# Remainders and transposes in another order; final norm by quarters in front of a branch

**Profiler page.** How to read it: one execution, slowest core, us unless ns; L and a number is a source line. 1 busy time by engine, 2 the same in 40 slices (tenths; PEclk the granted TensorE clock), 3 DMA queues, 4 the chain that set the end, 5 groups by cost and what they waited for, 6 DMA issues and landing times. The chain is left out here.

```text
span 1551.9 us, 18642 instructions
## 1 busy us (share of the span) xinstructions
PE 1480.4 (95%) x7651; PEld 1239.7 (80%) x7651; DVE 1176.8 (76%) x1071; ACT 978.8 (63%) x847; POOL 8.0 (1%) x12
## 2 busy tenths in 40 slices
PE   4988999998999899999999999999999999999995
PEld 4776788887988688888888888888888888888884
DVE  4566455445766698889888889889889889888983
ACT  4445544435346487777677777777677778677772
POOL 1000000000000000000000000000000000000000
PEclk9999999999999999999999999999999999999998
DMA  9332365553334399999999999999999999999971
GB/s 314 109 136 82 98 224 176 188 192 129 139 136 141 117 356 389 341 375 359 334 378 362 342 354 372 339 357 364 349 359 372 338 352 377 359 333 369 366 274 43
DMA packets 149150, 430.46 MB, mean 277 GB/s; under 512 B 9865, under 2 KB 32698, under 8 KB 149050
## 3 DMA queue, kind: packets, MB, share of 16 engines
q1 hardware_dynamic: 146128, 426.80, 75.4%
q10 hardware_dynamic: 2930, 2.39, 0.5%
HBM read 428.11 MB, written 1.05 MB: 277 GB/s over the span
## 5 line engine op out<-in xcount | busy, mean ns | idle before, releaser
L1886 DVE TENSOR_TENSOR hi_lo_e<-raw,hi_lo_e 128x2048 fp32r<-128x2048 f32 x168 | 383.0, 2289 | 93.8 <-ACT hi_lo_e L1387 92.9
L1886 DVE TENSOR_TENSOR hi_lo<-raw,hi_lo 128x2048 fp32r<-128x2048 f32 x168 | 381.1, 2286 | 27.9 <-ACT hi_lo L1387 27.8
L1387 ACT ACTIVATE hi_lo_e<-raw 128x2048 fp32r<-128x2048 f32 x168 | 321.9, 1918 | 115.8 <-PE work L523 67.6
L1387 ACT ACTIVATE hi_lo<-raw 128x2048 fp32r<-128x2048 f32 x168 | 321.9, 1918 | 95.1 <-PE work L523 62.9
L521 PE MATMUL work<-hi_lo,xt 128*128 128x512 f32 x776 | 307.9, 397 | 1.4 <-ACT A L1181 1.0
L523 PE MATMUL work<-hi_lo,xt 128*128 128x512 f32 x776 | 302.9, 390 | 0.0
L522 PE MATMUL work<-hi_lo,xt 128*128 128x512 f32 x776 | 302.6, 390 | 0.0
L344 DVE TENSOR_TENSOR hi_lo<-raw,hi_lo 128x2048 fp32r<-128x2048 f32 x69 | 157.7, 2290 | 123.5 <-ACT hi_lo L338 123.4
L338 ACT ACTIVATE hi_lo<-raw 128x2048 fp32r<-128x2048 f32 x69 | 131.5, 1911 | 86.3 <-PE acc L523 49.7
L521 PEld LDWEIGHTS work<-hi_lo,xt 128*128 128x128 f32 x776 | 145.9, 188 | 31.0 <-ACT A L1181 1.3
L523 PEld LDWEIGHTS work<-hi_lo,xt 128*128 128x128 f32 x776 | 145.7, 188 | 30.7
(11 more groups left out here) (277 smaller groups left out, 1835.6 us busy)
## 6 DMA issues: line engine op xcount, KB each, us to landing
raw<-in_w_gate_moe SPq DMA_DIRECT2D x112, 1024.0 KB, 6.6
raw<-in_w_up_moe SPq DMA_DIRECT2D x112, 1024.0 KB, 7.2
raw<-in_w_down_moe SPq DMA_DIRECT2D x112, 1024.0 KB, 7.1
raw<-in_w_in_c SPq DMA_DIRECT2D x32, 512.0 KB, 4.4
raw<-in_w_in_ab SPq DMA_DIRECT2D x24, 512.0 KB, 9.0
raw<-in_w_gate_ffn SPq DMA_DIRECT2D x22, 512.0 KB, 3.7
raw<-in_w_up_ffn SPq DMA_DIRECT2D x22, 512.0 KB, 4.8
raw<-in_w_down_ffn SPq DMA_DIRECT2D x22, 512.0 KB, 4.2
```

Of the source, the lines that this page charges most:

```text
L1387: nc.scalar.activation(ring_slot(c)[0], raw[:, raw_slot(c), :], ACT.Copy).then_inc(sem("split_hi"), 1)
L1886: nc.vector.tensor_tensor(low_, raw[:, raw_slot(c), :], high_.bitcast(F32), ALU.subtract).then_inc(sem("split_lo"), 1)
```

**Starting point.**

| | before |
|---|---|
| median of 3 runs | 1554.28 us |
| profiled execution | 1553.76 us, span 1551.9 us |
| granted TensorE clock, mean | 0.988 |
| TensorE matmul busy | 1480.4 us (95%) |
| VectorE busy | 1176.8 us (76%) |
| ScalarE busy | 978.8 us (63%) |
| read from memory | 428.11 MB |

**Computes.**

```python
def _rmsnorm(x, gain):
    y = x * rsqrt(mean(x * x, -1) + 1e-6)
    return y * gain

# layer 0: x += attention(rmsnorm(x)) @ w_out_ab
#          x += (silu(h @ w_gate) * (h @ w_up)) @ w_down      h = rmsnorm(x), inner width 2816
# layer 1: x += hgrn2(rmsnorm(x)) @ w_out_c                   8 heads, gated linear recurrence
#          x += sum over the 2 chosen of 8 experts of
#               gate[e] * ((silu(h @ w_gate[e]) * (h @ w_up[e])) @ w_down[e])   inner width 3584
return _rmsnorm(x, norm_final)
```

**Modification.** Ahead of the experts, the order of work changes in four places: the last products of the dense block and the residual sums against one remainder (`low("c", C_ORDER[0], 1)`), the second transposes of the recurrence's output (into `out_rows`), the second transposes inside the router product (at step 2 in place of 4, with a wait for each pair in place of one for all), and the product with the gain (`gained(1)`, behind the routing). One remainder and `gates_of(1)` move one step later in the recurrence. Behind the experts, the final norm moves in front of the branch: ScalarE squares `X` by quarters behind each addition, the table of Sqrt is loaded ahead of it, the gain is loaded while the last expert runs, token tile 0 is multiplied with the gain by VectorE and scaled by ScalarE, tile 1 is done in one instruction for each half by VectorE, and four stores of 128 x 512 write the result.

```diff
@@ -432,6 +432,11 @@
+        GAIN_SLOT = (N0 + NE * PER_EXPERT - RAW) % RAW
+        final_gain = raw[:, GAIN_SLOT, 0:D]
+        scrap = raw[:, (GAIN_SLOT + 1) % RAW, :].rearrange("p (q n) -> p q n", q=4)
+        scaled_out = raw[:, (GAIN_SLOT + 2) % RAW, :].rearrange("p (t n) -> p t n", t=T)
...
         done_at = {}
@@ -600,6 +605,10 @@
                             last.then_inc(sem("acc_full"), 1)
+                        if half == 0 and c == 1 and t == 0:
+                            pe.wait_ge(sem("hgrn_ready"), 2)
+                            transposed_part(XN, "hgrn_out", range(KD // 4, KD // 2))
+                            rest.extend(("hgrn_out", j) for j in range(KD // 4, KD // 2))
                         if half == c == 1 and t == 0:
@@ -623,11 +632,11 @@
                 for k in range(KD):
-                    if k == KD // 2 and rows:
+                    if k == 2 and rows:
                         pe.wait_ge(sem("acc_free"), 12)
                         transposed_part(X, rows, range(KD // 4, KD // 2))
-                        for j in range(KD // 4, KD // 2):
-                            evacuated(pe, (rows, j))
+                    if k >= KD // 2 and k % 2 == 0 and rows:
+                        evacuated(pe, (rows, k // 2))
                     for m in range(2):
@@ -764,12 +773,10 @@
             last_two = FG - 2, FG - 1
-            down_steps(last_two[0], [(0, 0), (1, 0)])
+            down_steps(last_two[0], [(0, 0)])
             hidden_rows(FG - 1)
-            down_steps(last_two[0], [(0, 1)])
-            down_steps(last_two[1], [(0, 0), (1, 0)])
-            down_steps(last_two[0], [(1, 1)])
-            down_steps(last_two[1], [(0, 1)])
+            down_steps(last_two[0], [(1, 0), (0, 1), (1, 1)])
+            down_steps(last_two[1], [(0, 0), (1, 0), (0, 1)])
             pe.wait_ge(sem("acc_free"), 6)
@@ -874,9 +881,6 @@
             out_rows("oc", 0, 4)
-            pe.wait_ge(sem("hgrn_ready"), 2)
-            transposed_part(XN, "hgrn_out", range(KD // 4, KD // 2))
-            rest.extend(("hgrn_out", j) for j in range(KD // 4, KD // 2))
             out_rows("oc", 1, 4)
@@ -1043,6 +1047,10 @@
             def items(p):
+                if p:
+                    sp.wait_ge(sem("tile0_ready"), 2 * p)
+                    sp.wait_ge(sem("tile1_ready"), 2 * p)
...
                 def item(i, e, first, last):
@@ -1064,12 +1072,19 @@
                 item(NE * p + NE - 1, NE - 1, False, True)
+                sp.wait_ge(sem("split_lo"), N0 + NE * PER_EXPERT * (p + 1) - RAW + 1)
+                sp.dma_start(final_gain, norm_final.rearrange("(a n) -> a n", a=1).partition_broadcast(P)).then_inc(sem("final_in"), 16)
+                if p:
+                    sp.wait_ge(sem("tile0_ready"), 2 * p + 2)
+                    sp.wait_ge(sem("tile1_ready"), 2 * p + 2)
             passes(sp, items)
...
-            for t in range(T):
-                sp.wait_ge(sem("out_ready"), t + 1)
-                sp.dma_start(out[0, P * t:P * t + P, :], XN[:, t, :]).then_inc(sem("out_done"), 16)
-            sp.wait_ge(sem("out_done"), 16 * T)
+            for c in range(2):
+                for t in range(T):
+                    sp.wait_ge(sem(f"tile{t}_ready"), c + 1)
+                    sp.dma_start(out[0, P * t:P * t + P, 512 * c:512 * c + 512], scaled_out[:, t, 512 * c:512 * c + 512])\
+                        .then_inc(sem("out_done"), 16)
+            sp.wait_ge(sem("out_done"), 16 * 2 * T)
@@ -1462,7 +1477,23 @@
                 if last:
+                    nc.scalar.activation(small[:, WARM:WARM + 1], consts[:, C_ONE:C_ONE + 1], ACT.Sqrt)
                     scaled(par, i + 1, chunk_of(STRIPS, GU + DOWN[-1] - 1, first, last))
...
+            def final_rows(p):
...
+                for n in range(4):
+                    c, t = divmod(n, 2)
+                    act.wait_ge(*spare_free(t, NE * p + NE - 1, USE_LAST_Y + c))
+                    nc.scalar.activation(scrap[:, n, :], X[:, t, 512 * c:512 * c + 512], ACT.Square,
+                                         accum_out=small[:, PART + 2 * c + t:PART + 2 * c + t + 1])\
+                        .then_inc(sem("final_squares"), 1)
+                act.wait_ge(sem("final_ms"), p + 1)
+                nc.scalar.activation(small[:, MS:MS + 2], small[:, MS:MS + 2], ACT.Sqrt).then_inc(sem("final_rms"), 1)
+                act.wait_ge(sem("final_rs"), p + 1)
+                for c in range(2):
+                    part = scaled_out[:, 0, 512 * c:512 * c + 512]
+                    nc.scalar.activation(part, part, ACT.Copy, scale=small[:, RS:RS + 1]).then_inc(sem("tile0_ready"), 1)
@@ -1471,11 +1502,8 @@
                 item(NE * p + NE - 1, 1, False, True)
+                final_rows(p)
             passes(act, items)
-            act.wait_ge(sem("x_final"), 1)
-            act.dma_start(raw[:, 0, 0:D], norm_final.rearrange("(a n) -> a n", a=1).partition_broadcast(P)).then_inc(sem("final_in"), 16)
-            norm(1, (sem("x_final"), 1), (sem("x_final"), 1))
@@ -1729,9 +1757,9 @@
                     low("ff", g, 2)
-            low("c", C_ORDER[0], 1)
             sums = [(sem("ffn_sums"), n + 1) for n in range(3)] + [(sem("down_used"), FG)]
             residual(sums, which=range(2))
+            low("c", C_ORDER[0], 1)
             evacuate_T("mix1", gain["mix1"], range(KD // 4))
@@ -1850,8 +1878,9 @@
                     rows_scaled(1)
+                if n == 5:
                     low("c", 4, 0)
-                if n == 5:
+                if n == 6:
                     gates_of(1)
@@ -1905,8 +1934,6 @@
             evacuate_T("ffn1", gain["ffn1"], range(KD // 4, KD // 2))
-            dve.wait_ge(sem("acc_free"), 12)
-            gained(1)
             part_root("ffn1")
@@ -1936,6 +1963,8 @@
                 .then_inc(sem("top_gap"), 1)
+            dve.wait_ge(sem("acc_free"), 12)
+            gained(1)
@@ -2055,8 +2084,24 @@
                         add_y(col, USE_LAST_Y + col)
-                    for t in range(T):
-                        dve.wait_ge(*spare_free(t, i, USE_LAST_Y + 1))
...
+            def final_rows(p):
...
+                for t in range(T):
+                    dve.wait_ge(*spare_free(t, NE * p + NE - 1, USE_LAST_Y + 1))
+                dve.wait_ge(sem("final_in"), 16 * (p + 1))
+                nc.vector.tensor_tensor(scaled_out[:, 0, :], X[:, 0, :], final_gain, ALU.mult)
+                dve.wait_ge(sem("final_squares"), 4 * p + 4)
+                link(nc.vector.tensor_tensor(small[:, MS:MS + 2], small[:, PART:PART + 2], small[:, PART + 2:PART + 4], ALU.add))
+                nc.vector.tensor_scalar(small[:, MS:MS + 2], small[:, MS:MS + 2], 1.0 / D, EPS, ALU.mult, ALU.add)\
+                    .then_inc(sem("final_ms"), 1)
+                dve.wait_ge(sem("final_rms"), p + 1)
+                nc.vector.reciprocal(small[:, RS:RS + 2], small[:, MS:MS + 2]).then_inc(sem("final_rs"), 1)
+                dve.wait_ge(sem("final_rs"), p + 1)
+                for c in range(2):
+                    at = slice(512 * c, 512 * c + 512)
+                    nc.vector.scalar_tensor_tensor(scaled_out[:, 1, at], X[:, 1, at], small[:, RS + 1:RS + 2], final_gain[:, at],
+                                                   ALU.mult, ALU.mult).then_inc(sem("tile1_ready"), 1)
@@ -2066,13 +2111,8 @@
                 item(NE * p + NE - 1, 1, False, True)
+                final_rows(p)
             passes(dve, items)
-            dve.sem_inc(sem("x_final"), 1)
-            norm(1)
-            dve.wait_ge(sem("xn_ready"), 4)
-            dve.wait_ge(sem("final_in"), 16)
-            for t in range(T):
-                nc.vector.tensor_tensor(XN[:, t, :], XN[:, t, :], raw[:, 0, 0:D], ALU.mult).then_inc(sem("out_ready"), 1)
```

**Effect.** The edit saved 1.3% of the run time.

| | before | changed |
|---|---|---|
| median | 1554.05 us (4 runs) | 1534.07 us (4 runs, 1533.21 to 1534.32) |
| profiled execution | 1553.76 us, span 1551.9 us | 1533.21 us, span 1531.4 us |
| granted TensorE clock, mean | 0.988 | 0.991 |
| TensorE matmul busy | 1480.4 us (95%) | 1476.2 us (96%) |
| VectorE busy | 1176.8 us | 1176.6 us |

The ratio is 0.9869, with a 95% interval of 0.9852 to 0.9887: 20.0 us less. The forecast was 1539.5 us with a range of 1536 to 1544, so the kernel is faster than even the range allowed. Work did not shrink: VectorE is as busy as before. TensorE's standing time did.

What follows compares the result with a forecast made beforehand. TensorE was taken to pace the expert stage, which passes on gains made ahead of it, with a serial tail setting the end. 1554.3 - 7.2 (ahead of the experts) - 7.8 (tail) = 1539.3 us; forecast 1539.5, range 1536 to 1544.

Steps and rivals of the forecast that it cites:

- the three places named ahead of the experts: TensorE's waits at the dense block's end, the recurrence's output and the router product; claimed gain 7.2 us in sum.
- the tail: Behind the experts: the end comes 7.8 us after the last addition in place of 15.6, a gain of 7.8 us.
- the end of the dense block: Dense feed-forward block's end: TensorE's 4.22 us wait goes, less 0.8 us of new idle, leaving 3.4 us gain.
- the router: Router product: transposes two steps earlier, second half after each pair's evacuation; 1.9 us taken of 2.28.
- a new wait on an evacuation: Dense block's end: the remainder now stands before the evacuation, estimated at 0.8 us of new TensorE idle.
- The prediction's way to slower: Expert stage: clock 0.98 in place of 1.00 over 984 us adds 20 us, hence 1559 us; slower given 0.01.
- the rival by which the transfers pace it: Expert stage: transfers at a 0.98 share pace it, the 7.2 us are lost, time near 1547; no chance given.
- The transposes moved ahead of a product: Recurrence's output: second transposes ahead of twelve matmuls (about 2.7 us), which cover their evacuation; gain 1.9 us.
- The gain product behind the routing: Ahead of the experts: the moved gain product fits in VectorE's wait for the rank; no size given.
- The steps to the scaled result: Tail: 2.3 us from the last addition to the scale, then 1.4 us of scaling by halves.
- The stores: Tail, behind the scaling: about 3.7 us of stores beside VectorE's branch.
- VectorE's branch: Tail, behind the scaling: VectorE's own branch takes 4.1 us, beside about 3.7 us of stores.

**Why the prediction was wrong.**

The direction was right and so were the three places named ahead of the experts, but the time lies 1.9 us below the range. The kernel takes 20.0 us less in place of the 14.8 forecast, because two terms ahead of the experts were missing or too small, and a third, in the tail, was too large. Gains of single places are differences of two traces, laid against each other by the count of matmuls.

**The main cause.** TensorE is the busy engine, and it stood still for results that VectorE delivered late, because of the order of the two engines' lists. The change takes such standing away at four places ahead of the experts, 13.8 us by the two traces. In the recurrence (4.0 us) it was VectorE's order: a weight remainder came ahead of a result that TensorE needed. At the end of the dense block (5.8 us) it was the same, but most of the gain came from TensorE's own order, which frees the buffer of that remainder earlier. At the recurrence's output (2.1 us) and in the router (1.9 us) TensorE now transposes earlier and has products to run while the transposes are evacuated. The final norm ahead of the branch gives 6.1 us in the trace; alone in the kernel before it took the time from 1554.07 to 1547.71 us, 6.4 us less. 13.8 and 6.4 make 20.2, against 20.0 measured for the whole: the two parts add up.

**The recurrence was not priced: the step that failed most.** The prediction counted three places where TensorE stands ahead of the experts. There was a fourth, of 2.43 us, at the level products of the recurrence (small matmuls, one set for each level), and the diff moved a remainder and the gates there by one step. With only these two put back in the changed kernel the wait was again 2.43 us, TensorE ran at half clock behind it, and the kernel took 1537.62 us in place of 1534.07. In the kernel before, VectorE stood 2.56 us for ScalarE's high part and then spent 2.29 us on the remainder, all ahead of the multiplication that the next level needed; the gates came only behind that multiplication.

**The end of the dense block was priced at 3.4 us and gave 5.8.** The prediction took the wait of 4.22 us and subtracted 0.8 us for a new wait on an evacuation, which it laid to the remainder now standing ahead of it. It left out a wait of 0.83 us for the last transposed hidden rows, which goes because more products now stand between those transposes and their use. And the subtracted wait was not new: with TensorE kept busy through the old wait by spare transposes, the kernel before shows a wait of 0.84 us on the same evacuation; it had been hidden, because TensorE ran too slowly to arrive early. The changed kernel has 0.99 us there, and 0.84 us with the remainder back in its old place, so the remainder itself adds only about 0.15 us. The prediction also named VectorE's order first; with only VectorE's order put back, the 60 matmuls at the end of the block took 13.92 us, against 18.12 before and 12.30 in the changed kernel, so TensorE's order alone brings 4.2 of the 5.8. With both orders put back there the kernel took 1538.59 us, 4.5 us more than the changed kernel. So by the medians this place is worth somewhat less than the 5.8 us of the traces, and the recurrence 3.6 in place of 4.0.

**The clock was forecast as a risk, and it was a gain.** The prediction's way to slower was a lower granted clock in the expert stage through denser work. The rows show the reverse. Behind the wait of 4.22 us and behind that of 2.43 us the kernel before ran 3.4 us each at 1.2 GHz in place of 2.4; in the changed kernel both places are at full clock, and a window of 200 us in the expert stage is at 1.00 in both. With the 4.22 us filled but for 0.84 with spare transposes (one execution) the clock stayed at 1.00, so standing was what had brought it down there. The Trainium skill, "TensorE: Matmul & The Clock Gate", section "What's actually happening", ties the array's half rate to how idle TensorE has recently been, and these traces agree with it. The gain was 1.5 us behind the level products. At the end of the dense block the clock by itself was worth only 0.5 us, as those 60 matmuls went from 18.12 to 17.63 us with full clock and the wait kept.

**What held.** The expert stage handed everything on: 986.67 us before, 986.69 after, so the rival by which the transfers pace it is refuted, at a DMA share of 0.98. That the two agree so closely is luck, as the same stretch took 985.9 to 987.2 us in other traces; the rival asked for 7.2 us more. The transposes moved ahead of a product took away the 1.88 us wait (2.1 us gained for 1.9 forecast). The router gave 1.9 for 1.9, and part of that match is luck too: the stretch took 16.8 to 17.8 us in traces with the new order and 18.6 to 20.8 us with the old. Neither of these two was put back alone. The gain product behind the routing cost TensorE nothing: it waits 2.1 and 0.5 us for the routing in both kernels.

**The tail was priced at 7.8 us and gave 6.1.** The steps to the scaled result were right (3.5 us from the last addition, 3.7 forecast). The stores were not: 5.98 us from the last scaled half to the end, where 3.7 were forecast from the kernel before. Of these 5.98 us, 2.57 pass until SyncE has issued the last store and 3.41 from there to the end; in the kernel before it was 0.38 and 2.85 behind the last write of the result. So it is mostly the issuing that grew. Four other kernels with the same tail took 5.1 to 5.7 us, so the gain of the tail lies between 6.1 and 7.0 us by the trace taken. VectorE's branch, forecast to end last at 4.1 us, ended 3.1 us behind the last scaled half and bounded nothing. In the kernel before, the chain of what ended last has this at the branch:

```profile
1537.33 0.07 DVEq L428
1537.40 3.03 issue
1540.43 0.03 DVEq L2070
```

VectorE does nothing for 3.03 us behind the compare-and-branch, and in the 4 us around it (1537 to 1541) the core's DMA moved only two packets, both on its instruction queues. The Trainium skill, "Runtime: NRT & Kernel Launch", section "Instruction fetch mechanics", says that a taken branch beyond the instructions at hand has to fetch its target by DMA first; the 3.03 us and the two packets are in line with it. With two stores in place of four the kernel took 1533.90 us, the same, so the number of stores is not the reason; what makes issuing them slower than before was not settled. A store beside the branches of other engines is the candidate, argued and not shown.

**What to carry to other kernels.**

List every wait of the busy engine ahead of the stage that passes time on, and ask of each line of a diff which of them it touches: a move of one step that looks like tidying was worth 3.6 us here. A wait of the busy engine can cost more than its length when the clock falls behind it (2.43 us of waiting cost 4.0), and the fall can cost less than half the slow stretch (0.5 us for 3.4) when the next thing it needs comes from another engine anyway; keeping the engine busy with spare work tells the two apart. Do not carry the duration of a transfer over to a place where it starts beside other work: the stores took 3.2 us behind the last write before and 5.98 after, for a reason that stayed open.

**What the runs showed of the hardware that was not expected.**

- A wait of 2.43 us between bursts of small matmuls was followed by half clock in all four kernels that had it, and none of the four without it fell to half clock there. The half-clock stretch was 3.4 us in the kernel before at both places, and 6.7 us in the two kernels that put one of the orders back, with the same waits of 4.23 and 2.43 us.
- The issue of a store on SyncE is not a fixed time: 0.36, 0.43, 0.87 and 1.44 us for four in a row in the changed kernel, 0.36 and 0.36 for two before, 0.36 and 1.37 for two of the same form beside the branches. In three other kernels with the same four stores the third was the slow one (1.28 to 1.49 us) and the fourth took 0.43 to 0.49.
